# Expert rows of a two-layer MoE network by way of DRAM: x fetched by place, results of six expert pairs fetched by token

## The edit

x is stored to a DRAM tensor `x_rows` once it is final for the experts. The first group (pairs 0 and 1) is gathered by matmuls as before. For pairs 2 to 7, GpSimd starts an indirect DMA of 128 rows by the place's token number (an empty place fetches a row of zeros), and TensorE transposes the 128x1024 tile in eight matmuls. The token numbers come out of the matmuls that place the weights, as a third column. The results of pairs 0 to 5 are copied whole to SBUF by ScalarE and stored to `y_rows` by place; when all six are stored, four indirect DMAs (two tiles of tokens, first and second expert) fetch each token's rows, and VectorE adds them to x in four operations of 128x1024, between the splitting of pair 6's result and the adding of its scatter. Pairs 6 and 7 are scattered by matmuls as before. A token's row of a pair that was not stored, or of a place past 64, is the row of zeros. VectorE has eight more small operations for the row numbers. Buffers lie in places that are free in this part. Cut to its core:

```diff
+BY_ROWS = 6
...
@@ ScalarE
+                for t in range(TILES):
+                    act.dma_start(x_rows[t * P:(t + 1) * P, :], xt[:, t, :]).then_inc(rows_stored, 16)
...
-                        act.wait_ge(selt_full, r * PAIRS + p + 1)
-                        act.activation(selT[:, :, :], SELT, ACT.Copy).then_inc(selT_ready, 1)
+                        if p >= BY_ROWS:
+                            act.wait_ge(selt_full, scatters(r, p) + 1)
+                            act.activation(selT[:, :, :], SELT, ACT.Copy).then_inc(selT_ready, 1)
...
+                    def store_y(p):
+                        if p >= 2:
+                            act.wait_ge(y_stored[p % 2], 16 * (r * BY_ROWS // 2 + p // 2))
+                        act.wait_ge(y_half_full, r * PAIRS + p + 1)
+                        act.activation(y_out[p % 2][:, 0:512], Y[:, 0:512], ACT.Copy).then_inc(y_staged, 1)
+                        act.wait_ge(d_used, r * PAIRS + p + 1)
+                        act.activation(y_out[p % 2][:, 512:1024], Y[:, 512:1024], ACT.Copy).then_inc(y_staged, 1)
+                        act.wait_ge(y_staged, 2 * (r * BY_ROWS + p + 1))
+                        act.dma_start(y_rows[p * P:(p + 1) * P, :], y_out[p % 2][:, :]).then_inc(y_stored[p % 2], 16)
...
                     for p in range(1, PAIRS):
                         tanh(p)
                         turned(p - 1)
-                        high_y(p - 1)
+                        (store_y if p - 1 < BY_ROWS else high_y)(p - 1)
@@ GpSimd
+                pool.wait_ge(rows_stored, 32 + 16 * TILES * (layer + 1))
+                pool.wait_ge(indices_ready, 2 * layer + 1)
+                for q in range(2, PAIRS):
+                    if q >= 4:
+                        pool.wait_ge(fill_full, layer * N_FILLS + FILL_INDEX[f"rows{q - 2}_1"] + 1)
+                    pool.indirect_dma_start(by_place[q % 2][:, :], None, x_rows[:, :],
+                                            bass.IndirectOffsetOnAxis(ap=token_of[:, q:q + 1], axis=0)
+                                            ).then_inc(rows_landed[q % 2], 16)
+
+                pool.wait_ge(indices_ready, 2 * layer + 2)
+                for i in range(2):
+                    pool.wait_ge(y_stored[i], stores(layer, i))
+                pool.wait_ge(b_used, layer * PAIRS + 6)
+                for t in range(TILES):
+                    for k in range(2):
+                        pool.indirect_dma_start(back[2 * t + k][:, :], None, y_rows[:, :],
+                                                bass.IndirectOffsetOnAxis(ap=row_of[:, k, t:t + 1], axis=0)
+                                                ).then_inc(back_landed[t], 16)
@@ VectorE
+                    def turned_rows(q):
+                        for b in range(2):
+                            bank_ = filled(f"rows{q}_{b}")
+                            gain = param("g_ffn", layer)[:, 4 * b:4 * b + 4].unsqueeze(2).broadcast_to([P, 4, P])
+                            dve.tensor_tensor(xg[q // 2 % 2][:, 4 * b:4 * b + 4, q % 2 * P:(q % 2 + 1) * P],
+                                              bank_.rearrange("p (c s) -> p c s", c=4), gain,
+                                              ALU.mult).then_inc(fills_taken, 1)
+
+                    def add_back():
+                        dve.wait_ge(fills_taken, r * N_FILLS + FILL_INDEX[f"rows{PAIRS - 1}_1"] + 1)
+                        for k in range(2):
+                            for t in range(TILES):
...
+                                dve.tensor_tensor(xt[:, t, :], xt[:, t, :], back[2 * t + k][:, :],
+                                                  ALU.add).then_inc(back_added, 1)
+                        dve.wait_ge(back_added, (r + 1) * 2 * TILES)
...
+                    find_rows()
                     for p in range(PAIRS):
+                        if p == PAIRS - 1 and BY_ROWS < PAIRS - 2:
+                            add_back()
+                        if p >= BY_ROWS + 2:
+                            scattered(p - 2)
+                        if 1 <= p < PAIRS - 1:
+                            turned_rows(p + 1)
                         hidden(p)
-                        if p >= 2:
-                            scattered(p - 2)
-                        if p >= 1:
+                        if p > BY_ROWS:
                             low_y(p - 1)
-                        if p < PAIRS - 2:
-                            for b in range(2):
-                                gathered(p // 2 + 1, 2 * (p % 2) + b)
+                    if BY_ROWS == PAIRS - 2:
+                        add_back()
@@ TensorE
+                    def turn_rows(q):
+                        pe.wait_ge(rows_landed[q % 2], 16 * (r * (PAIRS - 2) // 2 + q // 2))
+                        for b in range(2):
+                            bank_ = fill(f"rows{q}_{b}")
+                            for c in range(4):
+                                ins = pe.transpose(bank_[:, c * P:(c + 1) * P], by_place[q % 2][:, (4 * b + c) * P:
+                                                                                            (4 * b + c + 1) * P],
+                                                   const("ident"))
+                            ins.then_inc(fill_full, 1)
...
                         if p >= 1:
                             turn_hidden(p - 1)
-                        if p >= 2:
+                        if p >= BY_ROWS + 2:
                             scatter(p - 2)
+                        if 1 <= p < PAIRS - 1:
+                            turn_rows(p + 1)
+                        if p > BY_ROWS:
+                            turn_selection(p - 1)
                         if p >= 1:
-                            turn_selection(p - 1)
                             down(p - 1)
-                        if p < PAIRS - 2:
-                            for b in range(2):
-                                gather(p // 2 + 1, 2 * (p % 2) + b)
```

More of the change, by code:

```diff
@@ L66 @@
 FILLS = [f"gather0_{b}" for b in range(4)] + ["weights"]
-for _p in range(PAIRS):
-    FILLS += [f"scatter{_p - 2}_{i}" for i in range(4)] if _p >= 2 else []
-    FILLS += [f"gather{_p // 2 + 1}_{2 * (_p % 2) + b}" for b in range(2)] if _p < PAIRS - 2 else []
+for _p in range(1, PAIRS):
+    FILLS += [f"scatter{_p - 2}_{i}" for i in range(4)] if _p >= BY_ROWS + 2 else []
+    FILLS += [f"rows{_p + 1}_{_b}" for _b in range(2)] if _p < PAIRS - 1 else []
 FILLS += [f"scatter{_p}_{i}" for _p in (PAIRS - 2, PAIRS - 1) for i in range(4)]
@@ L115 @@
                   ("group", 16),
[L116 removed]
+                  ("quarters", GROUPS + EXPERTS), ("ids", 2), ("base", 16), ("by_rows", 16)):
     CONST[_name] = (_at, _at + _n)
@@ L126, with build @@
 QUARTER = P // 4
-DVE_LAYER_STEPS = 42
+DVE_LAYER_STEPS = 46
 ACT_LAYER_STEPS = 2
-def build(nc, x, positions, mix_weights, moe_weights, params, g_final, constants, out):
+def build(nc, x, positions, mix_weights, moe_weights, params, g_final, constants, out, x_rows, y_rows):
     import concourse.bass as bass
@@ L219, in build @@
     sq_dump, _ = place("sq_dump", [P, TILES, D_MODEL], F32, gates_at + 8192)
+    by_place = [place(f"rows{i}", [P, D_MODEL], F32, gates_at + i * 4096)[0] for i in range(2)]
+    back = [place(f"back{i}", [P, D_MODEL], F32, at)[0]
+            for i, at in enumerate((hn_at, hn_at + 4096, hTf_at, hTf_at + 4096))]
+    y_out = [place(f"y_out{i}", [P, D_MODEL], F32, gates_at + 8192 + i * 4096)[0] for i in range(2)]
+    x_again, _ = place("x_again", [P, TILES, D_MODEL], F32, hh_at)
     y_hi, _ = place("y_hi", [P, D_MODEL], F32R, gates_at + 8192)
@@ L234, in build @@
     hidT, _ = place("hidT", [P, 2, P])
-    tokw, _ = place("tokw", [P, TILES, EXPERTS, 2])
-    scomb, _ = place("scomb", [P, PAIRS, 2])
+    tokw, _ = place("tokw", [P, TILES, EXPERTS, 3])
+    scomb, _ = place("scomb", [P, PAIRS, 3])
+    token_of, _ = place("token_of", [P, PAIRS], U32)
+    row_of, _ = place("row_of", [P, 2, TILES], U32)
     slot_of, _ = place("slot_of", [P, TILES, EXPERTS])
@@ L359, in build @@
         quarters_full, quarters_ready = sem("quarters_full"), sem("quarters_ready")
+        rows_stored, indices_ready = sem("rows_stored"), sem("indices_ready")
+        rows_landed = [sem(f"rows_landed{i}") for i in range(2)]
+        y_staged, y_stored = sem("y_staged"), [sem(f"y_stored{i}") for i in range(2)]
+        back_landed, back_added = [sem(f"back_landed{t}") for t in range(TILES)], sem("back_added")
+        x_back = [sem(f"x_back{i}") for i in range(DEPTH)]
         out_ready, waits_carried = sem("out_ready"), sem("waits_carried")
@@ L395, in extra_passes, with scatters, stores @@
             return total, mine
+        def scatters(r, p):
+            return r * (PAIRS - BY_ROWS) + p - BY_ROWS
+        def stores(r, i):
+            return 16 * (r + 1) * len(range(i, BY_ROWS, 2))
         def fill_bank(name):
@@ L493, in _ @@
             squares(start=True)
+            act.wait_ge(filler_ready, 1)
```

(70 more changed lines are left out.)

25 lines of the change are left out of this document (15 added, 10 removed).

## The computation

```python
def hierarchical_moe(h, w_group_router, b_group_router, w_expert_router, b_expert_router,
                     w_gate, w_up, w_down):
    ...
    weights = p_group * top_p
    combine = jnp.sum(jax.nn.one_hot(expert_ids, N_EXPERTS, dtype=jnp.float32) * weights[..., None], axis=1)
    hid = jax.nn.silu(jnp.einsum('td,edf->tef', t, w_gate)) * jnp.einsum('td,edf->tef', t, w_up)
    out = jnp.einsum('tef,efd->td', hid * combine[:, :, None].astype(hid.dtype), w_down)
    return out.reshape(b, s, d)

def reference(x, positions, ...):
    for l in range(DEPTH):
        h = rmsnorm(x, g_mix[l])
        x = x + hybrid_mixer(h, positions, ...)
        h = rmsnorm(x, g_ffn[l])
        x = x + hierarchical_moe(h, ...)
    return rmsnorm(x, g_final)
```

## Where the time went without the edit

| | before |
|---|---|
| median of three runs | 773.72 us |
| the profiled execution: its own time, its span | 775.98 us, 774.2 us |
| TensorE (PE) busy | 744.0 us, 96% |
| VectorE (DVE) busy | 411.8 us, 53% |
| ScalarE (ACT) busy | 271.6 us, 35% |
| GpSimd (POOL) busy | 155.1 us, 20% |
| share of the chain that ended last | PE 79%, DVE 10%, POOL 5%, ACT 3%, DMA 2% |
| moved by DMA | 179.40 MB, mean 232 GB/s |
| granted clock of TensorE | 0.993 |

### Profiler output for the unedited kernel

The page is one execution under the profiler, slowest core; times in us unless marked ns, Lnnn a source line. Parts: engine busy times, 40 slices in busy tenths (PEclk is TensorE's granted clock), DMA queues, the critical chain, the costliest instruction groups (busy, mean ns, idle before and its releaser), DMA issues.

```text
span 774.2 us, 11846 instructions
## 1 busy us (share of the span) xinstructions
PE 744.0 (96%) x5056; PEld 570.2 (74%) x5056; DVE 411.8 (53%) x568; ACT 271.6 (35%) x371; POOL 155.1 (20%) x97
## 2 busy tenths in 40 slices
PE   8989999999999999999999999999999999999994
PEld 6987999999988554444489999989999874444432
DVE  5675556665475633343485745756555673343344
ACT  4555544545342011111256355454443320211112
POOL 2994695000020000000000448800002000000000
PEclk9999999999999999999999999999999999999997
DMA  8726575333389459998417367633437875799921
GB/s 330 281 99 200 176 260 186 110 124 149 124 365 362 168 220 403 403 403 337 176 56 259 139 198 237 211 136 115 159 109 312 318 294 218 287 383 392 407 106 55
DMA packets 28359, 179.40 MB, mean 232 GB/s; under 512 B 3792, under 2 KB 4368, under 8 KB 7696
## 3 DMA queue, kind: packets, MB, share of 16 engines
q1 hardware_dynamic: 24768, 173.03, 58.5%
q10 hardware_dynamic: 3536, 5.58, 2.3%
HBM read 174.07 MB, written 1.05 MB: 226 GB/s over the span
## 4 chain that ended last, share of the span: by engine, by line
PE 79%; DVE 10%; POOL 5%; ACT 3%; DMA 2%; issue 1%; DVEq 0%; POOLq 0%; SPq 0%; ACTq 0%
PE ps L1702 15%; PE ps L1309 14%; PE ps L1311 13%; PE ps L1310 13%; PE ps L1729 7%; PE ps L1674 4%; PE ps L1539 3%; DVE w_lo L829 2%; PE ps L1425 2%; POOL full_turns L757 2%; DVE xt L1215 2%; PE ps L1548 1%; DMA pos_i<-positions 1%; ACT w_hi L474 1%; POOL tables L758 1%; PE ps L1744 1%
## 5 line engine op out<-in xcount | busy, mean ns | idle before, releaser
L829 DVE TENSOR_TENSOR w_lo<-raw,w_hi 128x2048 fp32r<-128x2048 f32 x68 | 154.9, 2284 | 78.3 <-ACT w_hi L474 77.9
L1309 PE MATMUL ps<-hT_hi,w_lo 128*128 128x256 f32 x640 | 184.3, 288 | 0.0
L1310 PE MATMUL ps<-hT_lo,w_hi 128*128 128x256 f32 x640 | 180.9, 283 | 0.0
L1311 PE MATMUL ps<-hT_hi,w_hi 128*128 128x256 f32 x640 | 180.9, 283 | 0.0
L474 ACT ACTIVATE w_hi<-raw 128x2048 fp32r<-128x2048 f32 x68 | 121.0, 1785 | 167.0 <-PE ps L1311 153.5
L1309 PEld LDWEIGHTS ps<-hT_hi,w_lo 128*128 128x128 f32 x640 | 122.0, 191 | 3.5 <-issue 3.1
L1310 PEld LDWEIGHTS ps<-hT_lo,w_hi 128*128 128x128 f32 x640 | 122.1, 191 | 0.2
L1311 PEld LDWEIGHTS ps<-hT_hi,w_hi 128*128 128x128 f32 x640 | 122.1, 191 | 0.0
L1702 PE MATMUL ps<-ring,xg 128*64 128x512 f32 x512 | 113.3, 595 | 0.0
L1702 PEld LDWEIGHTS ps<-ring,xg 128*64 128x64 f32 x512 | 35.5, 137 | 67.0 <-issue 65.1
L725 POOL TENSOR_SCALAR stat<-stat 128x2 f32<-128x2 f32 x5 | 1.0, 191 | 340.9 <-ACT hn L486 284.4
(11 more groups left out here) (257 smaller groups left out, 1298.5 us busy)
## 6 DMA issues: line engine op xcount, KB each, us to landing
ring<-moe_weights SPq DMA_DIRECT2D x96, 1024.0 KB, 9.8
raw<-mix_weights SPq DMA_DIRECT2D x64, 1024.0 KB, 4.9
raw<-mix_weights SPq DMA_DIRECT2D x4, 384.0 KB, 4.8
cst<-constants ACTq DMA_DIRECT2D x1, 1082.0 KB, 6.1
xt<-x SPq DMA_DIRECT2D x2, 512.0 KB, 4.5
raw<-mix_weights SPq DMA_DIRECT2D x2, 512.0 KB, 11.1
out<-hn SPq DMA_DIRECT2D x2, 512.0 KB, 2.7
gfin<-g_final ACTq DMA_DIRECT2D x1, 512.0 KB, 8.5
```

Source lines behind the costliest of these rows:

```text
L829: dve.tensor_tensor(lo[:, 0:width], raw[:, u % RAW_SLOTS, 0:width], hi[:, 0:width].bitcast(F32), ALU.subtract).then_inc(split_lo, 1)
L1309: pe.matmul(out_, lhs[1], rhs[0], start=start, stop=False, **kw)
L1310: pe.matmul(out_, lhs[0], rhs[1], start=False, stop=False, **kw)
L1311: return pe.matmul(out_, lhs[0], rhs[0], start=False, stop=stop, **kw)
```

## Timing with the edit

The edit cost 3.3% of the run time.

The kernel became slower: 798.35 us (795.75 to 803.94, median of four runs) against 773.45 us (771.47 to 776.71) before, a ratio of 1.0327 with a 95% interval of 1.026 to 1.0395.

The account below looks back on a forecast made before the run. The prediction took TensorE and the weight loads as limits of like size; the last gate_up ending as before or 1 to 3 us later, plus 5.4 us of additions less 2, gave 4 us a layer, 8 in all: 782 us, range 762 to 799.

Parts of the forecast that it names:

- TensorE looks like the limit, but the weights are a limit of the same size: Experts, before the change: TensorE's round of one pair lasts 15.7 us; loading a pair's 6.3 MB of weights takes 15.9 us.
- The rate of 396 GB/s: DMA engines mid-experts: 98% busy at this rate, used to price weights and added row traffic.
- TensorE's own round: Experts after the change: about 12.4 us (7.0 + 3.6 + 1.8 for transposes), alone worth 3.3 us a round, some 17 a layer.
- The row traffic takes back what the shorter rounds give, the last gate_up ends where it did or 1 to 3 us later: Experts' rounds: fetched x and stored results add 2.6 us of DMA a pair, making its DMA round 18.5 us.
- The forecast of 13 us for the traffic: Experts' weight loads: over five rounds the added row traffic brings the last weights 13 us later.
- Behind it 5.4 us of additions, less 2 us for one scatter: Layer end, after the last gate_up: four VectorE additions cost 5.4 us before the last scatters' sums; one scatter less returns 2.
- the 5.3 us that the bytes of the fetch need: Layer end: fetching 2.1 MB of results back occupies the DMA engines for 5.3 us.
- The other side of the forecast: Experts: rows fit DMA pauses, shorter rounds hold for half their length; some 8 us gained a layer, about 757 us; faster: 0.24.
- slack of about 10 us: Ring of weight loads: its slack at TensorE's last gate_up before the change, about 10 us, set against the longer DMA rounds.

## Afterwards

### Why the prediction had the direction and missed the size

The forecast was 782 us, 8 us slower, with a range of 762 to 799 us; the kernel came out 24.9 us slower, at 798.35 us, at the very end of the range.

**The main cause.** At the end of each layer TensorE waits until VectorE has added the fetched results, because VectorE does that before it empties the PSUM bank that the scatter of pair 6 needs. With the fetch and the additions left out the kernel took 778.01 us in place of 798.35, 20.3 us less, and the time from the last `gate_up` to the end of the layer fell from 31.0 to 16.1 us in the first layer and from 31.2 to 24.2 in the second. Some 7 us a layer are the additions: in the second layer VectorE did not wait for the rows at all, and TensorE's 5.8 us of waiting, with a slower `down` behind it, were for them. In the first layer 7.7 us of waiting for the rows come on top. There the last pair landed in DRAM 9.3 us after its store was issued, GpSimd needed 4.6 us until it started the last of four transfers, and that one landed 12.7 us later, beside the next layer's first weights. With those weights held back the rows landed in 6.1 us at most, VectorE did not wait for them, and the kernel took 793.32 us. The last weights, 4.5 us later in each layer, add 9.1 us to the 18.4 us of the two layer ends, and a first mixer that happened to be 4.1 us shorter takes some of it off.

**"TensorE looks like the limit, but the weights are a limit of the same size": held.** With all row traffic taken out, and TensorE's rounds as short as the change makes them, the kernel took 743.27 us and the DMA engines were fully busy at 419 GB/s in the middle of the experts; TensorE waited for weights in the last pairs. The rate of 396 GB/s that the forecast used was 6% low: it was what TensorE's pace had asked for (engines 98% busy), and not the most that they gave. TensorE's own round had been put at 12.4 us with 1.8 for the eight transposes; they took 0.87, and the first rounds 11.7.

**"The row traffic takes back what the shorter rounds give, the last gate_up ends where it did or 1 to 3 us later": nearly held.** It ended 4.5 us later in both layers, measured from the first selection. Of that, in the first layer, 3.5 us come from the first `down`, which ended 31.1 us after the first selection in place of 27.6: the first fetch of x took 8.5 us to land and stands ahead of it in TensorE's order, and the `down` itself took 5.75 us in place of 3.58, at a granted clock of 0.50. In the kernel without the fetch of results, which is the same up to there, the clock stayed at 1.00 and that `down` ended after 28.0 us; so 3.1 of the 3.5 us go with the clock. The queue of weight loads waited 18.5 us for it in place of 15.0. The forecast of 13 us for the traffic is borne out in size: leaving out the fetches of x and the stores too brought the last `gate_up` 14.7 us earlier in the first layer (2.6 of these by the first `down`) and 17.9 in the second, and the time from 778.01 to 743.27 us.

The Trainium skill, in "DMA: Bandwidth & Descriptors", section "Issuing engines are not separate DMA queues", says that transfers started by ScalarE, SyncE or GpSimd run on the same 16 DMA engines and interleave. The trace agrees: the rows were started by ScalarE and GpSimd, the weights by SyncE, and the median time to landing of a weight load was 16.0 us with the rows and 13.1 without them, at 420 and 419 GB/s in the same stretch.

**"Behind it 5.4 us of additions, less 2 us for one scatter": the step that failed.** The mechanism, VectorE's additions ahead of the sums that the last scatters wait for, was right. But 3.4 us a layer was counted for the closing stretch, and it grew by 13.1 and 5.3 us. The saved scatter gave 1.8 and 1.7 us (17.9 to 16.1 and 25.9 to 24.2 us, with fetch and additions left out). The additions were mis-sized: four of 1.22 us are 4.9, but with the sequencer's time behind them and TensorE's slower `down` after its wait they cost 7.0. And the waiting for the rows, 7.7 us in the first layer, was put at nothing: the 5.3 us that the bytes of the fetch need had been worked out and then not put on the path, and the store before it and the start on GpSimd were not priced at all. The rows to see it were there: in the kernel before, a ring load takes 9.8 us to land, which hinted that a store and a fetch, one behind the other on the same engines, could take about twice that, and behind the last `gate_up` only 17.9 us of work were left. So the direction was right and in part for the reason given, the additions; that a wait put at nothing did not carry the time past the range is luck.

**Storing fewer results** (four pairs in place of six) let the fetch start before the last two `gate_up`, and the additions ran while TensorE was still busy. The time behind the last `gate_up` went back to 17.4 us in the first layer, and the kernel took 783.98 us. It did not reach the kernel before: the last `gate_up` ended 119.7 and 117.3 us after the first selection in place of 113.1 and 113.2, with the fetched rows now ahead of the last weights. With x fetched by place but every result scattered by matmul, the kernel took 766.56 us, a ratio of 0.9923 to before; of the 7.1 us by which the two profiled executions differ 3.6 lie in the experts and the rest in the first mixer, so a gain by x alone is small at best. The costly half of the change is the way of the results. With only the results by rows and x gathered by matmuls it took 792.30 us.

**The other side of the forecast**, pauses of the DMA engines that swallow the rows, did not hold: with x alone fetched they were full from 300 us on (419 GB/s from 320 to 340 us). That TensorE still never waited for weights there is the lead that the ring of weights had over it, the "slack of about 10 us" of the forecast: rounds of 14.6 us against an estimated 16.3 us of loading fall behind by 8 us in five rounds.

What stays open: how much a fetch that is split could keep, so that each part follows its stored pair, and how much VectorE's order alone costs. Had it emptied the banks of pair 6 first and added the fetched results after, TensorE's last `down` could have run beside the fetch. Neither was tried.

### What to carry to other kernels

When TensorE is 98% busy and the DMA engines are 98% busy in the same stretch, a change that moves work from the one to the other can lose by its bytes: take the two periods of a round, add the new bytes to one and take the work from the other. The longer one is the new round as soon as the lead of the loads is used up; with x alone fetched it lasted to the end of the layer. A round trip through DRAM at the end of a stage is priced as a chain (the last store lands, the fetch is started, it lands beside whatever else is in the queues, the sum is made) and held against the work that is left at that point, not as bytes over bandwidth. What is added behind it is priced with those who wait for it: four additions of 1.22 us cost 7.0 us a layer here. Ask what the last stored piece is, and give that one to the old way early enough that the round trip runs beside other work.

### What the runs showed of the hardware

- Four indirect transfers of 128 rows of 4 KB kept GpSimd 0.94 us each, 1.24 us apart. They landed after 4.5 to 6.1 us where the next layer's first weights were held back, and after up to 12.7 us beside them.
- TensorE's clock fell after long waits, though not after each (the first `down` had 0.50 in one execution and 1.00 in another behind the same 8.5 us fetch of x), and the next work paid. After the 13.9 us wait in the first layer's closing stretch the granted clock from 384 to 396 us was 0.50, which is 1.2 of 2.4 GHz, and the 16 matmuls of `down` took 4.71 us in place of 3.61:

```profile
384.00:396.00 12.00, 2.30 (x6) 1.46 (x8) 6.90 (x8) 0.38 (x1) 0.00 (x0) 0.50 0.17 68
```

- The mixer of the first layer, which the change does not touch, was 4.1 us shorter after it. GpSimd's rope tables and VectorE's work on the attention weights run side by side until 56 us. Before, a `w_lo` subtraction took 4.26 us, and GpSimd's three steps `full_turns` 3.52, 4.71 and 4.71 us; after, the same took 2.94, and 2.78, 2.79 and 4.17 us (VectorE's timeline before, then after):

```profile
42.45 4.26 DVE L829 TENSOR_TENSOR w_lo<-raw,w_hi 128x2048 fp32r<-128x2048 f32 x1
```

```profile
42.73 2.94 DVE L898 TENSOR_TENSOR w_lo<-raw,w_hi 128x2048 fp32r<-128x2048 f32 x1
```

  The kernel with x gathered by matmul and results by rows had the long form (4.27 us), all the others the short one (2.92 to 2.96 us). What set it was not tried; that subtraction started at 42.45 and 42.56 us in the two kernels with the long form and between 42.70 and 43.30 us in the six with the short one. But that start is not what set it: the forms part earlier, as GpSimd's `full_turns` at 30 us took 3.5 and 3.6 us in the two and 2.8 in the six. The Trainium skill, in "SBUF — State Buffer", section "SBUF: two separate sides", says that a VectorE operation with two SBUF inputs and a GpSimd operation that reads SBUF take a shared pair of ports in turn, one blocked while the other has it. These are such operations, and both are longer in the long form, which agrees; which of the two came first, and that this decides, is not shown by a run here.
